# Splitting the weighted tile of a wide expert layer one tile ahead instead of two, in the last stage of a three-block kernel

## The chip, the cores and the metric

The kernel runs on one core of a Trainium2 chip. The number compared is the device time of one execution in microseconds (us). Before the change three runs gave 1961.78, 1959.87 and 1960.33 us, median 1960.33.

The core has a matrix engine (TensorE, PE in the rows; its loading of the stationary operand is listed apart as PEld), a vector engine (VectorE, DVE), an activation engine (ScalarE, ACT), GpSimd (POOL), and SyncE (SP), which here only issues the transfers of the weight stream. Each engine runs its own instructions strictly in the order written and waits on counting semaphores for the others.

## The reference

The reference is two transformer layers and a third block. The change touches only the last part of that third block, a layer of 16,384 experts (128 x 128), of which each token picks 16 for each of 8 heads:

```python
def _peer(h, w_q, subkeys, w_down, w_up):
    def body(hblk):
        ...
        eidx = jnp.take_along_axis(cidx, tj, axis=-1)
        w = jax.nn.softmax(tv, axis=-1)
        u = w_down[eidx]
        a = jax.nn.gelu(jnp.einsum('btd,btpkd->btpk', hblk, u).astype(jnp.float32))
        vv = w_up[eidx]
        return jnp.einsum('btpk,btpkd->btd', (w * a).astype(hblk.dtype), vv)
```

After it come a gated residual addition and a final RMS normalisation.

## The kernel before

The kernel computes all experts densely, since with 256 tokens nearly every tile of experts is wanted. The experts are cut into 128 tiles of 128. For each tile a *down* product gives 128 expert activations for 256 tokens, a GELU and the routing weights turn them into one row `WA[:, j, :]` (128 x 256), and an *up* product multiplies that row by the tile's 128 x 1024 up-weights and adds the result into four PSUM banks (2 halves of the tokens, `t`, by 2 halves of the model width, `g`).

Every fp32 product is done as three rounded products (`mm3`, lines 223 to 225): high x high, high x low, low x high, each operand having been split into a high part (a rounded copy) and a low part (the rest). In an up product the row of `WA` is the stationary operand and the weight piece the moving one, so a tile is 4 x 3 = 12 matmuls of 128 x 512.

Weights come as a stream of 529 pieces of 512 KB. SyncE loads piece q into `ring[q % 3]`. `split(q)` (lines 194 to 204) makes its high part on ScalarE (`wh`, line 201) and its low part on VectorE (`wl`, line 203). ScalarE waits there until the piece three earlier has been used by TensorE (`s_used`), as both share a buffer; VectorE waits for ScalarE (`s_high`); TensorE waits for VectorE (`s_low`). The piece's last matmul raises `s_used`.

The row of `WA` is split in the same way by `parts(u, ...)` on VectorE alone: `wah` (line 1847), then `wal` (line 1849), into one of three buffers (`u % 3`). `up` waits at its head for the parts of its own tile (line 1853, semaphore `weighted_parts`), then for `s_low`. Inside the loops TensorE's sequencer waits for `weighted_parts` on a register instruction that stands ahead of the first matmul (line 208); outside them the first matmul itself waits.

The order of work is written out by hand. The last part has four stages: 36 down products with the routing beside them on other engines, 64 down products with the routing matrices, 28 *pairs* (down of tile u + 100, up of tile u), and then the stage of the change: the 100 tiles 28 to 127, of which only the up product is left. Tile 28 + v (v = 0 to 99) is piece q2 + v there. `last_tile(v)` issues three things in this order: `parts` of a later tile on VectorE, `up` of the own tile on TensorE, `split` of the piece three ahead on ScalarE and VectorE. The first 6 tiles are written out, 84 run in a loop with 6 tiles in its body (`Fori`, line 1906), then `row_of` (line 1909) makes a gate row with 8 small VectorE instructions (line 1173), two fp32 matmuls (line 1176) and two ScalarE copies, and the last 10 tiles are written out.

In `last_tile` `parts` works two tiles ahead (`u + 2`), and waits until the tile three before that one, `u - 1`, has been multiplied. A call ahead of the stage does tile 29, and the pairs did tile 28.

Of the kernel before, what the change touches and what calls it, by code (L numbers as in the profile page):

```python
# [52 lines left out]
NE = 128  # L53
# [5 lines left out]
LEAD = FIRST + ROUTES  # L59
# [57 lines left out]
def build(nc, a, out):  # L117
# [76 lines left out]
    def split(q, i=None, low=V):  # L194

        s, rounds = (0, 0) if i is None else (i * BODY, i * (BODY // RING))
        slot = q % RING
        C.wait_ge(landed[slot], rounds * 16 + 16 * (q // RING + 1))
        if q >= AHEAD:
            C.wait_ge(s_used, s + (q - AHEAD + 1))  # L200
        C.activation(wh[q % AHEAD][:, :], ring[slot][:, :], ACT.Copy).then_inc(s_high, 1)  # L201
        low.wait_ge(s_high, s + (q + 1))
        low.tensor_tensor(wl[q % AHEAD][:, :], ring[slot][:, :], wh[q % AHEAD][:, :],  # L203
                          ALU.subtract).then_inc(s_low, 1)
# [1625 lines left out]
    def tile_row(j, n):  # L1830
        return WA[:, j, :] if isinstance(n, int) else WA[:, bass.ds(n + j, 1), :].rearrange("p a t -> p (a t)")
# [11 lines left out]
    def parts(u, n, used, s):  # L1843

        if used is not None:
            V.wait_ge(s_used, s + used)
        V.tensor_copy(wah[u % 3][:, :], tile_row(u, n)).then_inc(s_parts, 1)
        V.wait_ge(s_parts, n * 2 + (2 * u + 1))
        V.tensor_tensor(wal[u % 3][:, :], tile_row(u, n), wah[u % 3][:, :], ALU.subtract).then_inc(s_parts, 1)  # L1849

    def up(q, s, u, n):

        T.wait_ge(s_parts, n * 2 + (2 * u + 2))
        plain = isinstance(n, int)

        def products(h, l):
            for t in range(NT):
                ts = slice(t * P, (t + 1) * P)
                for g in range(2):
                    gs = slice(g * HALF, (g + 1) * HALF)  # L1860
                    last = mm3(bank[2 * g + t][:, :], (wah[u % 3][:, ts], wal[u % 3][:, ts]), (h[:, gs], l[:, gs]),
                               plain and u == 0, plain and u == NE - 1)
            return last
        piece_ops(q, s, products)
# [26 lines left out]
    q2 = q1 + 2 * (NE - LEAD)  # L1891

    def last_tile(v, i):
        n = 0 if i is None else i * BODY
        u, q = NE - LEAD + v, q2 + v
        if i is not None or u + 2 < NE:
            parts(u + 2, n, q, n)
        up(q, n, u, n)
        if i is not None or q + AHEAD < pieces:
            split(q + AHEAD, i)  # L1900

    V.wait_ge(s_weighed, NE - LEAD)
    parts(NE - LEAD + 1, 0, q2 - 2, 0)
    for v in range(BODY):
        last_tile(v, None)
    with nc.Fori(1, LEAD // BODY - 1, engines=(ENG.PE, ENG.Activation, ENG.DVE)) as i:
        for v in range(BODY):
            last_tile(v, i)
    ga2, ga2_done = row_of(WA[:, 16:20, :].rearrange("p j t -> p (j t)"),
                           WA[:, 12:16, :].rearrange("p j (a n) -> p (j a) n", a=2), 5 * KD)  # L1910
    for v in range((LEAD // BODY - 1) * BODY, LEAD):
        last_tile(v, None)
# [180 lines left out]
```

## Time and profile before

| | |
|---|---|
| median of three runs | 1960.33 us |
| the profiled execution: its time, its span | 1961.78 us, 1960.5 us |
| what lies around the span | 1.3 us |
| TensorE busy / VectorE / ScalarE / GpSimd | 90% / 65% / 46% / 14% |
| mean granted TensorE clock | 0.949 |
| the stage of the change | 1659.5 to 1947.4 us, 100 tiles |

The profile shows one execution. Busy shares are averages over very different stages, so they are read for the stage that matters, from about 1660 us on. A row of the timeline gives start and duration in us; what stands in square brackets is how long the engine had been idle before it and which instruction ended that. Matmuls overlap, so the pace of TensorE is the distance between two starts and not a duration.

### The profile page before, as it was taken

To read this page: it belongs to the slowest core of one execution; us is meant where nothing else is said; L and a number is where in the kernel's file an instruction comes from. 1 tells how busy PE (TensorE), PEld (TensorE's weight loads), DVE (VectorE), ACT (ScalarE), POOL (GpSimd) and SP (SyncE) were. 2 spreads that over 40 slices of the span, in tenths; PEclk is the share of its full clock that TensorE was granted. 3 is DMA by queue.
4 is the path that set the end of the run, shared out by engine and by line. 5 is a ranking of instruction groups with operands and counts; after the bars stand their busy time and mean duration, and the time that the engine had idled before them with its cause. 6 is when DMAs were issued, how large, how long until landed. Compare 5 with 4: busy or idle time off the path is not lost. (4 is left out here: it accounts for less than half of the span.)

```text
span 1960.5 us, 30857 instructions
## 1 busy us (share of the span) xinstructions
PE 1759.0 (90%) x10814; PEld 1553.0 (79%) x10814; DVE 1280.5 (65%) x2259; ACT 901.8 (46%) x1568; POOL 273.6 (14%) x168
## 2 busy tenths in 40 slices
PE   7767999888888999769677998899999999999996
PEld 6645999677768998658556998899999998888884
DVE  4455566665676566655566799477787656666665
ACT  4543444345444443434534443577775444333332
POOL 0112000030112000211120689400000000000000
PEclk9978999999997999889878999999999999999998
DMA  7512556746553557435302444444444555555552
GB/s 264 203 43 91 172 182 227 244 150 221 177 187 110 182 182 279 139 104 191 122 5 86 162 162 150 140 141 140 140 141 146 187 183 183 191 184 190 184 190 97
DMA packets 85595, 317.41 MB, mean 162 GB/s; under 512 B 9536, under 2 KB 9808, under 8 KB 84864
## 3 DMA queue, kind: packets, MB, share of 16 engines
q1 hardware_dynamic: 76464, 278.43, 43.2%
q10 hardware_dynamic: 7776, 26.50, 3.8%
q0 software_dynamic: 1264, 11.25, 1.5%
q8 instruction: 58, 0.95, 0.2%
q14 instruction: 33, 0.27, 0.0%
HBM read 315.08 MB, written 1.05 MB: 161 GB/s over the span
## 5 line engine op out<-in xcount | busy, mean ns | idle before, releaser
L201 ACT ACTIVATE wh<-ring 128x1024 fp32r<-128x1024 f32 x529 | 559.6, 1059 | 805.1 <-PE bank L225 747.2
L203 DVE TENSOR_TENSOR wl<-ring,wh 128x1024 fp32r<-128x1024 f32 x477 | 587.1, 1233 | 502.2 <-ACT wh L201 501.7
L223 PE MATMUL bank<-xh,wh 128*128 128x256 f32 x2008 | 584.7, 291 | 25.2 <-DVE xl L327 9.0
L224 PE MATMUL bank<-xl,wh 128*128 128x256 f32 x2008 | 574.4, 286 | 0.0
L225 PE MATMUL bank<-xh,wl 128*128 128x256 f32 x2008 | 573.8, 286 | 0.0
L223 PEld LDWEIGHTS bank<-xh,wh 128*128 128x128 f32 x2008 | 391.5, 195 | 33.6 <-issue 9.5
L224 PEld LDWEIGHTS bank<-xl,wh 128*128 128x128 f32 x2008 | 391.9, 195 | 1.2
L225 PEld LDWEIGHTS bank<-xh,wl 128*128 128x128 f32 x2008 | 391.3, 195 | 0.0
L223 PE MATMUL bank<-wh,wa_high 128*128 128x512 f32 x512 | 203.5, 398 | 2.8 <-issue 2.1
L224 PE MATMUL bank<-wl,wa_high 128*128 128x512 f32 x512 | 202.4, 395 | 0.0
L225 PE MATMUL bank<-wh,wa_low 128*128 128x512 f32 x512 | 202.2, 395 | 0.0
L223 PE MATMUL bank<-wh,xh 128*128 128x512 f32 (+1 forms) x336 | 135.3, 403 | 18.0 <-DVE wl L203 13.8
L203 POOL TENSOR_TENSOR wl<-ring,wh 128x1024 fp32r<-128x1024 f32 x52 | 143.6, 2777 | 29.1 <-ACT wh L201 29.0
L224 PE MATMUL bank<-wl,xh 128*128 128x512 f32 (+1 forms) x336 | 132.7, 395 | 0.0
L225 PE MATMUL bank<-wh,xl 128*128 128x512 f32 (+1 forms) x336 | 132.6, 395 | 0.0
L223 PEld LDWEIGHTS bank<-wh,wa_high 128*128 128x128 f32 x512 | 96.4, 188 | 25.9 <-issue 2.8
L225 PEld LDWEIGHTS bank<-wh,wa_low 128*128 128x128 f32 x512 | 96.2, 188 | 23.4
L224 PEld LDWEIGHTS bank<-wl,wa_high 128*128 128x128 f32 x512 | 96.2, 188 | 22.1 <-issue 0.5
L142 POOL DMA_DIRECT2D ring<-in_g_final x1 | 0.6, 576 | 684.3 <-DVE wl L203 684.3
L223 PEld LDWEIGHTS bank<-wh,xh 128*128 128x128 f32 x336 | 65.5, 195 | 34.9 <-DVE wl L203 14.7
L1748 ACT ACTIVATE onehot_j<-onehot_j,route_w 128x128 f32<-128x128 f32 x256 | 81.5, 397 | 3.4 <-DVE onehot_j L1740 3.4
L225 PEld LDWEIGHTS bank<-wh,xl 128*128 128x128 f32 x336 | 65.3, 194 | 13.6
(434 smaller groups left out, 2238.1 us busy)
## 6 DMA issues: line engine op xcount, KB each, us to landing
ring<-in_stream SPq DMA_DIRECT2D x529, 512.0 KB, 3.3
ada<-in_w_ada ACTq DMA_DIRECT2D x48, 512.0 KB, 4.2
rows<-in_rows POOLq DMA_DIRECT2D x2, 2560.0 KB, 11.6
con<-in_early POOLq DMA_DIRECT2D x1, 2078.0 KB, 10.0
x_feature_major<-in_x_fm ACTq DMA_DIRECT2D x4, 256.0 KB, 7.9
x<-in_x_tm POOLq DMA_DIRECT2D x1, 1024.0 KB, 8.2
weighted<-in_subkeys POOLq DMA_DIRECT2D x1, 1024.0 KB, 5.2
out<-weighted SPq DMA_DIRECT2D x2, 512.0 KB, 2.7
```

The costliest lines, as they stand in the source:

```text
L142: engine.dma_start(dst, src).then_inc(sem, 16)
L201: C.activation(wh[q % AHEAD][:, :], ring[slot][:, :], ACT.Copy).then_inc(s_high, 1)
L203: low.tensor_tensor(wl[q % AHEAD][:, :], ring[slot][:, :], wh[q % AHEAD][:, :], ALU.subtract).then_inc(s_low, 1)
L223: T.matmul(o, left[0], right[0], start=start, stop=False, skip_group_check=True)
L224: T.matmul(o, left[0], right[1], start=False, stop=False, skip_group_check=True)
L225: return T.matmul(o, left[1], right[0], start=False, stop=stop, skip_group_check=True)
L1748: last = C.activation(row, row, ACT.Copy, scale=wT[:, TB * g + k:TB * g + k + 1])
```

## The change

`last_tile` now splits the parts of the next tile (`u + 1`) rather than of the one after (`u + 2`). The row's buffer was then last read by tile `u - 2`, so the wait on `s_used` asks for one piece less. In the first two tiles that reader belongs to the pairs, which use up two pieces a tile, and the count is written out for them. The call of `parts` for tile 29 ahead of the stage goes, as `last_tile(0)` makes it.

```diff
     def last_tile(v, i):
         n = 0 if i is None else i * BODY
         u, q = NE - LEAD + v, q2 + v
-        if i is not None or u + 2 < NE:
-            parts(u + 2, n, q, n)
+        if i is not None or u + 1 < NE:
+
+            used = q - 1 if i is not None or v >= 2 else q2 - 2 * (2 - v) + 2
+            parts(u + 1, n, used, n)
         up(q, n, u, n)
         if i is not None or q + AHEAD < pieces:
             split(q + AHEAD, i)
 
     V.wait_ge(s_weighed, NE - LEAD)
-    parts(NE - LEAD + 1, 0, q2 - 2, 0)
     for v in range(BODY):
         last_tile(v, None)
```

On VectorE, at the head of the stage (lines with `+` are new, with `-` gone; `wa_high2`, `wa_low2` are the parts of tile 29, `wa_high0` and `wa_low0` those of tile 30, `wa_high1` and `wa_low1` of tile 31; `wl0`, `wl1`, `wl2` are the low parts of the pieces three, four and five after the stage's first):

```order
 L1847 CAST wa_high2<-weighted 128x256
 L1849 TENSOR_TENSOR wa_low2<-weighted,wa_high2 128x256
+L203 TENSOR_TENSOR wl0<-ring0,wh0 128x1024
 L1847 CAST wa_high0<-weighted 128x256
 L1849 TENSOR_TENSOR wa_low0<-weighted,wa_high0 128x256
-L203 TENSOR_TENSOR wl0<-ring0,wh0 128x1024
+L203 TENSOR_TENSOR wl1<-ring1,wh1 128x1024
 L1847 CAST wa_high1<-weighted 128x256
 L1849 TENSOR_TENSOR wa_low1<-weighted,wa_high1 128x256
-L203 TENSOR_TENSOR wl1<-ring1,wh1 128x1024
+L203 TENSOR_TENSOR wl2<-ring2,wh2 128x1024
```

The two parts of tile 30 stood ahead of the first `wl`; now they stand behind it, and so on for each later tile: every pair of parts has moved behind one more `wl`.

On VectorE again, at the end of the stage (`wa_high2` and `wa_low2` are here the parts of tile 125, the next two pairs those of tiles 126 and 127; `wl0` is the low part of the stream's last piece, `wl2` of the one before):

```order
 L1847 CAST wa_high2<-weighted 128x256
 L1849 TENSOR_TENSOR wa_low2<-weighted,wa_high2 128x256
-L203 TENSOR_TENSOR wl2<-ring2,wh2 128x1024
+L203 TENSOR_TENSOR wl0<-ring0,wh0 128x1024
 L1847 CAST wa_high0<-weighted 128x256
 L1849 TENSOR_TENSOR wa_low0<-weighted,wa_high0 128x256
-L203 TENSOR_TENSOR wl0<-ring0,wh0 128x1024
 L1847 CAST wa_high1<-weighted 128x256
 L1849 TENSOR_TENSOR wa_low1<-weighted,wa_high1 128x256
```

The parts of tile 126 now follow the low part of the last piece, where they followed that of the piece before, and those of tile 127 come at once behind them. On TensorE, ScalarE and the queue of SyncE nothing changes its place, and the number of VectorE operations on data is the same.

## Rows read from the trace of the kernel before

**Rows 1.** Window; busy us (count): PE, PEld, DVE, ACT, POOL; clock, DMA share, GB/s

```profile
1664.00:1911.00 247.00, 247.00 (x1060) 198.87 (x1059) 164.15 (x265) 93.29 (x88) 0.00 (x0) 1.00 0.57 187
```

**Rows 2.** Waits, 1664 to 1911 us: total us, times, longest us

```profile
ACT wh L201 <- PE bank L225: 153.0, 88, 1.7
DVE wl L203 <- ACT wh L201: 81.1, 89, 1.2
```

**Rows 3.** The chain that ended last, by line, 1664 to 1911 us

```profile
by line: PE bank L223 33.4%; PE bank L225 33.3%; PE bank L224 33.3%
```

**Rows 4.** Timeline, one tile of the loop: start, duration, engine, line, [idle before]

```profile
1799.32 0.40 PE L225 MATMUL bank<-wh,wa_low 128*128 128x512 f32 x1
...
1799.56 0.40 PE L223 MATMUL bank<-wh,wa_high 128*128 128x512 f32 x1
1799.75 1.06 ACT L201 ACTIVATE wh<-ring 128x1024 fp32r<-128x1024 f32 x1 [1.74 <-PE bank L225]
...
1800.85 1.23 DVE L203 TENSOR_TENSOR wl<-ring,wh 128x1024 fp32r<-128x1024 f32 x1 [0.91 <-ACT wh L201]
...
1801.99 0.29 DVE L1847 CAST wa_high<-weighted 128x256 fp32r x1
...
1802.31 0.43 DVE L1849 TENSOR_TENSOR wa_low<-weighted,wa_high 128x256 fp32r<-128x256 f32 x1
1802.36 0.40 PE L223 MATMUL bank<-wh,wa_high 128*128 128x512 f32 x1
1802.55 1.06 ACT L201 ACTIVATE wh<-ring 128x1024 fp32r<-128x1024 f32 x1 [1.74 <-PE bank L225]
```

**Rows 5.** Timeline, head of the stage, where TensorE waited for `parts`

```profile
1658.38 0.40 PE L225 MATMUL bank<-wh,wa_low 128*128 128x512 f32 x1
...
1658.97 0.43 DVE L1849 TENSOR_TENSOR wa_low<-weighted,wa_high 128x256 fp32r<-128x256 f32 x1
1659.45 0.50 PE L223 MATMUL bank<-wh,wa_high 128*128 128x512 f32 x1 [0.68 <-DVE wa_low L1849]
1659.79 0.40 PE L224 MATMUL bank<-wl,wa_high 128*128 128x512 f32 x1
...
1662.12 0.40 PE L225 MATMUL bank<-wh,wa_low 128*128 128x512 f32 x1
1662.36 0.40 PE L223 MATMUL bank<-wh,wa_high 128*128 128x512 f32 x1
...
1662.61 1.06 ACT L201 ACTIVATE wh<-ring 128x1024 fp32r<-128x1024 f32 x1 [2.69 <-PE bank L225]
```

**Rows 6.** Timeline, VectorE in a feed-forward loop, wait on a register instruction

```profile
206.87 0.29 DVE L1026 CAST h_high<-h_full 128x256 fp32r<-128x256 f32 x1
...
207.20 0.43 DVE L1028 TENSOR_TENSOR h_low<-h_full,h_high 128x256 fp32r<-128x256 f32 x1
```

**Rows 7.** Timeline, behind the loop: the gate row and the tiles after it

```profile
1913.98 1.65 DVE L1173 TENSOR_SCALAR weighted<-keep,mod 128x128 f32<-128x128 f32 x8
...
1922.26 1.06 ACT L201 ACTIVATE wh<-ring 128x1024 fp32r<-128x1024 f32 x1 [1.77 <-PE bank L225]
```

**Rows 8.** A window of the down products, and a stalled matmul start there

```profile
1206.00:1216.00 10.00, 8.01 (x65) 7.61 (x64) 9.93 (x3) 4.00 (x6) 10.00 (x4) 1.00 0.38 120
...
1218.98 0.38 PE L223 MATMUL bank<-xh,wh 128*128 128x256 f32 x1 [1.25 <-POOL wl L203]
...
1219.21 0.28 PE L224 MATMUL bank<-xl,wh 128*128 128x256 f32 x1
```

**Rows 9.** Windows and timeline in the first block, TensorE at its two clock levels

```profile
132.00:134.00 2.00, 2.00 (x7) 1.36 (x5) 1.26 (x3) 1.28 (x2) 0.00 (x0) 0.51 0.00 0
134.00:136.00 2.00, 2.00 (x10) 1.19 (x9) 1.86 (x4) 0.52 (x1) 0.00 (x0) 1.00 0.00 0
...
132.46 1.49 PE L820 MATMUL bank<-sb_l,con 128*128 128x384 f32 x2
...
134.97 0.91 PE L820 MATMUL bank<-sb_l,con 128*128 128x384 f32 x2
```

## The prediction

> **What bounds the kernel now.** I read the busy time by windows first, to see whether TensorE has any slack in the stage that changes. It has none: in the 247 us from 1664 to 1911 us its row shows 247 us busy, at a granted clock of 1.00, which is the 2.4 GHz level [rows 1]. The list of waits of the same stretch names only two waiters, ScalarE for a used piece and VectorE for ScalarE's high part; TensorE is not in it [rows 2]. The chain that ended last is matmuls and nothing else [rows 3]. So here every microsecond by which TensorE starts a tile late reaches the end of the program, and nothing that VectorE saves is worth anything. The question is only whether VectorE still delivers the stationary operand in time.
>
> The timeline of one tile gives all the distances [rows 4]. A tile's first matmul starts at 1799.56 and the next tile's at 1802.36, 2.80 us apart for 12 matmuls, 0.233 each. The last matmul of the tile before starts at 1799.32; ScalarE, released by its end, starts the high part of the piece three ahead at 1799.75, that is 0.19 after the tile boundary. VectorE starts the low part (`wl`) at 1800.85, the cast of `parts` at 1801.99 and its subtraction at 1802.31, ending at 1802.74. That is 3.04 us from ScalarE's start to an operand that TensorE can use, if its wait takes the 0.05 that it took at the head of the stage, where the subtraction ended at 1659.40 and the matmul started at 1659.45 [rows 5].
>
> **The change part by part.** *The parts stand one tile later on VectorE.* Nothing runs longer on VectorE and its period stays the tile's. Before, the subtraction that ended at 1802.74 was for the tile after the one that starts at 1802.36, and so 2.4 us early. Now it is for the very tile that wants to start at 1802.36, and is 0.38 us late, 0.43 with the wait. That stall is new and lies on TensorE, which has no slack.
>
> How it repeats: let A(v) be the start of tile 28 + v. Tile v + 2 needs its parts; VectorE reaches them only behind the `wl` of the piece v + 3, this waits for ScalarE, and ScalarE for the end of tile v. So A(v+2) cannot be before A(v) + the length of tile v + 0.19 + 3.04. It is a loop over two tiles, and the tile between them runs without a stall, because its parts were made one step earlier. A tile that starts after a stall is longer than 2.80: its first weight load is no longer hidden. At the head of the stage the first matmul starts at 1659.45 and the second at 1659.79, 0.34 apart instead of 0.233, and the next tile starts at 1662.36, so it takes 2.91 [rows 5]. A stall in the down products shows the same 0.11: 0.23 between the first two starts, where 256 columns otherwise come every 0.12 [rows 8]. I take 0.11.
>
> Two tiles then take 2.91 + 0.19 + 3.04 = 6.14 us against 5.60 now: 0.54 more, of which 0.43 is the stall and 0.11 the exposed load. Whether the stall falls on every second tile, or half of it on each, is equal in the sum.
>
> How often: tile 28 waits at its head for the pairs' parts as before, and tile 29 has its parts early. Tiles v = 2, 4, ... 88 stall, 44 times, up to the gate row. Behind it tile v = 90 is free (its parts stand ahead of the 8 gate instructions for which TensorE waits anyway [rows 7]), 92, 94, 96 and 98 stall, and 99 does not. 48 times 0.54 is 25.9 us.
>
> *Small terms.* Outside the loop ScalarE starts later behind the last matmul: 1662.61 against a boundary of 1662.36, 0.25 instead of 0.19 [rows 5], and 1922.26 after the gate row [rows 7] with the same lag. Seven stalls (v = 2, 4, 6 and the last four) hang on such a start: 7 x 0.06 = 0.4 us. Inside the loop TensorE's sequencer waits for the parts on a register instruction and issues the first matmul behind it. The trace shows no such wait on TensorE that blocks. The nearest rows are VectorE's in a feed-forward loop: the subtraction, which waits that way, starts 0.33 after the cast [rows 6], against 0.32 where the instruction waits itself [rows 4]. So 0.01 by the nearest row; between nothing and 0.10 (half of ScalarE's whole lag behind a matmul, 0.19, as an upper end) I take the row: 42 x 0.01 = 0.4 us, with 4.2 kept as the upper end.
>
> *What is free.* The call that did tile 29 ahead of the stage goes and the same work comes with tile 28: no instruction more. At the head the parts of tile 30 no longer precede the first `wl`, but that one waited for ScalarE's part, which starts only at 1662.61 [rows 5]. The looser wait on `s_used` gives nothing, since the `wl` just ahead on VectorE already stands behind a later use. The stream's loads follow the `wl`, now slower: 512 KB per 3.07 us is 171 GB/s where the stage moves 187 [rows 1], so no transfer becomes late. The gate row's 8 VectorE instructions at 1913.98 are released as before.
>
> *Sum.* 25.9 + 0.4 + 0.4 = 26.7 us. The profiled execution took 1961.78 us (span 1960.5 and 1.3 around it), so 1988.5 by it; it is the slowest of the three runs, and on the median of 1960.33 this is **1987.0 us**.
>
> *The pace of the matmuls.* The row shows 0.233 us per 512 columns at clock 1.00, in an unbroken stream [rows 4]. By 2.4 GHz alone 512 columns are 0.213 us. If a short rest let the next tiles run at that, a tile would be 12 x 0.213 = 2.56 (2.67 behind a stall) and two tiles 2.67 + 3.23 = 5.90: 0.30 more instead of 0.54, 48 x 0.30 = 14.4 us, 1975.6 with the small terms. Against it: behind the stall at 1659.45 the starts from 1659.79 to 1662.12 are 10 steps in 2.33 us, so 0.233 again [rows 5]. The Trainium skill (TensorE: Matmul & The Clock Gate, "Back-to-back issue gap") states 215.7 ns between isolated warm matmuls of 512 columns and about 131 ns in a sustained stream; this case's rows show neither, and the measurement decides.
>
> **The rivals.** *A, the exposed load costs nothing.* If TensorE could load the first weights before the low parts are there, each pair costs 0.43: 20.6 + 0.8 = 21.4, **1981.8**. For it: the cast is done 0.4 us before the subtraction. Against it: the semaphore count asks for both, and both stalls seen pay 0.11 [rows 5, 8].
>
> *B, the register wait on TensorE is dear.* 0.10 per stall in the loop: **1991**. For it: it is the only wait on this path that no row shows. Against it: rows 6.
>
> *C, the matmul pace rises after a rest*: **1976**, as above.
>
> *D, the clock falls.* 48 rests of TensorE, in the record some 0.27 us each (0.43 less the 0.17 by which a matmul's end trails the next start). If they brought the half level (1.2 GHz) to a quarter of the tiles, each would take at least 1.49 / 0.91 = 1.6 times as long by the rows at the two levels [rows 9]: 24 x 1.8 = 43 us, up to 24 x 2.8 = 67 where the time doubles, so about 2030 to 2055. Against it: in the down products TensorE is busy 8.01 of 10 us, with rests like the 1.25 us ahead of 1218.98, and keeps 1.00 [rows 8]; here it would be busy about 96%, with rests a fifth as long. The Trainium skill ("A second HAM failure mode: psum-queue depth-cycling", TensorE: Matmul & The Clock Gate) tells of a kernel whose frequent micro-idles between groups of matmuls made the clock swing between its two levels; that rule would make this rival the result, and rows 8 speak against it.
>
> *E, not slower.* VectorE is idle 0.91 us ahead of each `wl` [rows 4], and the cast and subtraction take about 0.75. If the looser wait let the parts of the next tile run in that gap, ahead of the `wl`, TensorE would never wait: **1960**, no change. It decides at 0.43 us: the way from ScalarE's start to the parts must shrink from 3.04 to 2.61. For it is that gap; against it is the order of VectorE's program, in which the parts of tile v + 2 stand behind the `wl` of piece v + 3, and an engine takes no instruction ahead of another.
>
> **How the numbers follow.** Forecast 0.80, A 0.07, B 0.05, C 0.02, D 0.03, E 0.03. A measurement of this kernel can tell 0.2%, 3.9 us, from no change. Faster has no mechanism here: 0.01, taken from E, and 0.02 for within 0.2%; slower 0.97. The range goes from just under A to just above B, 1981 to 1992, which leaves out C, D and E.
>
> **What would show it.** In the changed profile's stage: TensorE starts tiles 2.91 and 3.23 us apart in turn (or 3.07 each); it now appears in the list of waits, first matmul for the `parts` subtraction, about 47 times and some 13 us in all; its busy share is about 96%, the clock still 1.00, the transfer rate about 171 GB/s; the loop's 90 tiles end near 1936 instead of 1911.7; the rest is unchanged, and the 10 last tiles give 2.4 us more. No such wait on TensorE would make the prediction wrong at its root; tiles with 0.233 between their first two starts speak for A, a distance over 0.05 between the subtraction's end and the matmul for B, a clock under 1.00 for D.

## The result and the profile after

The changed kernel is slower: 1991.82 us (median of 4 runs, 1986.82 to 1992.25) against 1960.1 us (4 runs, 1955.97 to 1961.78), a ratio of 1.016 with a 95% interval of 1.0137 to 1.0182. The forecast was 1987.0 us in a range of 1981 to 1992.

The median lies 0.2 us below the upper end of that range, an end set by rival B and not by the forecast's own sum.

Its profiled execution took 1994.71 us, its span is 1993.4 us. The page of the profile hardly tells what happened: TensorE's share falls from 90% to 89%.

```profile
PE 1774.5 (89%) x10814; PEld 1547.9 (78%) x10814; DVE 1279.4 (64%) x2259; ACT 901.5 (45%) x1568; POOL 273.3 (14%) x168
```

The window of the stage does. It answers to [rows 1]; the columns are busy us by engine, then clock, DMA share and GB/s:

```profile
1664.00:1911.00 247.00, 233.39 (x958) 173.58 (x956) 147.64 (x239) 83.72 (x79) 0.00 (x0) 1.00 0.50 169
```

In 247 us TensorE is busy 233.4 instead of 247, the clock is still 1.00, and the stream is down from 187 to 169 GB/s, which is the slower tiles and not their cause: the list of waits names no transfer. The waits, from 1664 to 1940 us, answer to [rows 2] (total us, times, longest):

```profile
ACT wh L201 <- PE bank L225: 182.6, 89, 2.7
DVE wl L203 <- ACT wh L201: 107.8, 89, 1.9
PEld bank L223 <- DVE wl L203: 32.8, 42, 0.8
PE bank L223 <- DVE wa_low L1849: 15.4, 44, 0.4
```

TensorE is in the list now: 44 times its first matmul of a tile waited, 0.35 us each, for the subtraction of `parts`. The row above it, for the weight load of the same instruction, names `wl`. That is the releaser of the piece's low part, for which the matmul waits too; it had long been done, and the sequencer had been held one instruction earlier, at the wait for the parts. The chain that ended last answers to [rows 3]:

```profile
by line: PE bank L223 19.1%; issue 17.9%; ACT wh L201 17.3%; PE bank L225 15.4%; PE bank L224 15.0%; DVE wa_low L1849 6.9%; DVE wa_high L1847 4.7%; DVE wl L203 2.4%; DVEq L1847 0.7%; DVEq L1848 0.6%; ACTq L200 0.0%
```

Where it was three lines of matmuls it is now matmuls for about half, and for the rest ScalarE's high part (17.3%), `wl`, the cast and the subtraction. The "issue" share is mostly `wl` at work: the chain in order of time (start, length, what) books only its first piece to its line, and the rest as issue up to the cast, for which nothing is waited:

```profile
1804.04 0.05 DVE wl L203
...
1804.32 0.86 issue
...
1805.94 0.12 issue
```

The 0.12 us behind the subtraction are the wait on TensorE. So the chain runs once through ScalarE and VectorE for every tile that it spends on TensorE. One turn of this loop, two tiles long, in the timeline:

```profile
1799.55 1.06 ACT L201 ACTIVATE wh<-ring 128x1024 fp32r<-128x1024 f32 x1 [1.74 <-PE bank L225]
1799.85 0.50 PE L223 MATMUL bank<-wh,wa_high 128*128 128x512 f32 x1 [0.34 <-DVE wa_low L1849]
...
1802.75 0.40 PE L223 MATMUL bank<-wh,wa_high 128*128 128x512 f32 x1
1802.95 1.06 ACT L201 ACTIVATE wh<-ring 128x1024 fp32r<-128x1024 f32 x1 [2.34 <-PE bank L225]
...
1804.04 1.22 DVE L203 TENSOR_TENSOR wl<-ring,wh 128x1024 fp32r<-128x1024 f32 x1 [1.51 <-ACT wh L201]
...
1805.18 0.28 DVE L1847 CAST wa_high<-weighted 128x256 fp32r x1
...
1805.50 0.42 DVE L1849 TENSOR_TENSOR wa_low<-weighted,wa_high 128x256 fp32r<-128x256 f32 x1
...
1806.06 0.49 PE L223 MATMUL bank<-wh,wa_high 128*128 128x512 f32 x1 [0.34 <-DVE wa_low L1849]
1806.39 0.39 PE L224 MATMUL bank<-wl,wa_high 128*128 128x512 f32 x1
```

Tiles start at 1799.85, 1802.75 and 1806.06: 2.90 without a stall in between, then 3.31. The two take **6.21 us** instead of 5.60. ScalarE starts 0.20 behind the tile boundary, as in [rows 4]. From there to the matmul at 1806.06 it is 3.11 us. The subtraction ends at 1805.92 and the matmul starts 0.14 later. The first two matmuls of the stalled tile are 0.33 apart, as in [rows 5].

At the head of the stage, ahead of the loop, the same way ends differently:

```profile
1668.96 0.42 DVE L1849 TENSOR_TENSOR wa_low<-weighted,wa_high 128x256 fp32r<-128x256 f32 x1
...
1669.44 0.49 PE L223 MATMUL bank<-wh,wa_high 128*128 128x512 f32 x1 [0.33 <-DVE wa_low L1849]
```

End at 1669.38, start at 1669.44: 0.06 only.

The stage as a whole, from the first matmul of tile 28 to the end of the last matmul of tile 127:

```profile
1663.24 0.50 PE L223 MATMUL bank<-wh,wa_high 128*128 128x512 f32 x1 [0.67 <-DVE wa_low L1849]
...
1979.90 0.40 PE L225 MATMUL bank<-wh,wa_low 128*128 128x512 f32 x1
```

That is 1980.30 - 1663.24 = 317.06 us. Before, it began at 1659.45 [rows 5] and ended with this row, at 1947.37, so it took 287.92:

```profile
1946.97 0.40 PE L225 MATMUL bank<-wh,wa_low 128*128 128x512 f32 x1
```

The stage is 29.1 us longer. The rest of the difference between the two profiled executions, 3.8 us, was there when the stage began (1663.24 against 1659.45), in code that is the same in both. I use the length of the stage as the measure below, since it repeats within 0.4 us where the time ahead of it does not.

### The profile page after: what moved, and what is told of

Same layout as the page of the kernel before. It is cut to its first block and busy times, and to the rows that moved or that the text cites. A ratio compares the mean times of both kernels' runs of the same rounds, so it can differ in the third digit from the quotient of the medians.

```text
span 1993.4 us, 30871 instructions
## 1 busy us (share of the span) xinstructions
PE 1774.5 (89%) x10814; PEld 1547.9 (78%) x10814; DVE 1279.4 (64%) x2259; ACT 901.5 (45%) x1568; POOL 273.3 (14%) x168
## 5 line engine op out<-in xcount | busy, mean ns | idle before, releaser
L223 PE MATMUL bank<-wh,wa_high 128*128 128x512 f32 x512 | 208.8, 408 | 19.5 <-DVE wa_low L1849 17.4
L203 POOL TENSOR_TENSOR wl<-ring,wh 128x1024 fp32r<-128x1024 f32 x52 | 143.4, 2775 | 29.2 <-ACT wh L201 29.2
```

What stands on the lines that cost most here:

```text
L223: T.matmul(o, left[0], right[0], start=start, stop=False, skip_group_check=True)
```

## The experiments

Theory: the parts of a tile lie on a loop over two tiles (TensorE's tile, ScalarE's high part, VectorE's `wl` and `parts`), and what makes the kernel slower is how much this loop exceeds two tiles of matmuls. Rivals: a fixed cost per tile of the new order or counts; a load on VectorE as such; a threshold; part of the loss from the stages ahead. All stage lengths are taken from the profiles as above; times are medians, and the kernel before, run beside them on the same chip, had a median of 1961.23 us (changed again, half of the low part, two waits, late wait) and 1960.19 us (the others).

**The changed kernel again.** No edit.

> The changed kernel as it is, beside the kernel before on one chip. Theory (a loop over two tiles: 2.90 + 0.20 + 3.11 = 6.21 us for two tiles against 5.60, 48 times 0.61): 29.3 us over the kernel before, so about 1989, in every round. Rival (part of the 31.7 us seen so far comes from the stages ahead of the change): 31 to 33 us over before, with the stage itself at 29.

1989.17 us, ratio 1.0118 (1.0075 to 1.0161). Its stage took 316.70 us, 28.8 over 287.92, as the first time. The whole difference of the medians, 27.9 us, is within 1 us of the stage's. It began the stage at 1657.91 us, earlier than the kernel before in its profile. So the 31.7 us of the first comparison was 29 of the stage, and the rest did not come again; it is no more than the uncertainty of medians over a few runs, and the rival that the stages ahead lose time has nothing left to explain.

**Half of the low part.** The stage's `split` makes the low part for 512 columns only.

```diff
-        low.tensor_tensor(wl[q % AHEAD][:, :], ring[slot][:, :], wh[q % AHEAD][:, :],
+        low.tensor_tensor(wl[q % AHEAD][:, 0:cols], ring[slot][:, 0:cols], wh[q % AHEAD][:, 0:cols],
                           ALU.subtract).then_inc(s_low, 1)
...
-            split(q + AHEAD, i)
+            split(q + AHEAD, i, cols=512)
```

> The changed kernel, but in its last stage the low part of each weight piece is made for 512 of 1024 columns (the rest keeps older values). Theory: the stall is the way through VectorE; wl becomes some 0.54 us shorter, the way from ScalarE's start to the operand 2.57 instead of 3.11 us, two tiles may take 2.80 + 0.20 + 2.57 = 5.57, under the 5.60 of the matmuls, so no stall: 1960 to 1962. Rival (one tile ahead is dear for another reason, in the waits and counts or the order on TensorE): stays at about 1990.

1963.5 us, ratio 0.9996 (0.997 to 1.0023): the loss is gone although the parts are still one tile ahead. The stage took 291.16 us. The order, the counts and the waits are all those of the changed kernel, so the rival of a fixed cost falls. But the stage is not back at 287.92; 3.2 us are left, where the theory had none. The timeline of two tile boundaries shows them (PEld is the weight load):

```profile
1800.10 0.40 PE L223 MATMUL bank<-wh,wa_high 128*128 128x512 f32 x1
...
1802.33 0.42 DVE L1849 TENSOR_TENSOR wa_low<-weighted,wa_high 128x256 fp32r<-128x256 f32 x1
...
1802.67 0.40 PE L225 MATMUL bank<-wh,wa_low 128*128 128x512 f32 x1
1802.88 0.19 PEld L223 LDWEIGHTS bank<-wh,wa_high 128*128 128x128 f32 x1 [0.25 <-issue]
1802.90 0.47 PE L223 MATMUL bank<-wh,wa_high 128*128 128x512 f32 x1
...
1803.21 0.39 PE L224 MATMUL bank<-wl,wa_high 128*128 128x512 f32 x1
...
1805.13 0.43 DVE L1849 TENSOR_TENSOR wa_low<-weighted,wa_high 128x256 fp32r<-128x256 f32 x1
...
1805.68 0.19 PEld L223 LDWEIGHTS bank<-wh,wa_high 128*128 128x128 f32 x1 [0.18 <-issue]
1805.78 0.41 PE L223 MATMUL bank<-wh,wa_high 128*128 128x512 f32 x1
...
1806.02 0.39 PE L224 MATMUL bank<-wl,wa_high 128*128 128x512 f32 x1
```

The subtraction ends at 1802.75, ahead of the tile's turn at 1802.90, and no stall is recorded on TensorE's matmuls. Yet the weight load starts only at 1802.88, 0.13 behind the subtraction and 0.02 ahead of its matmul, and the next matmul is 0.31 behind instead of 0.23. At the next boundary the subtraction ends at 1805.56 and the load starts at 1805.68, 0.10 ahead of its matmul, and the next matmul is 0.24 behind: next to nothing is lost, although in the unbroken stream a load starts with the matmul before, 0.23 ahead. The other boundaries of this run fit: loads that start 0.10 to 0.12 ahead lose at most 0.01, those at 0.05 lose about 0.05, those at 0.02 to 0.03 lose 0.07 to 0.09, and behind a real stall it is 0.11. So in this run the load had to start about 0.10 us ahead of its matmul, less than half the 0.23 between two matmuls. Counted so the loop comes out: 2.80 for the tile, 0.20, 2.45 from ScalarE's start to the end of the subtraction (1800.30 to 1802.75), 0.13 and 0.10 are 5.68, and two tiles take 1805.78 - 1800.10 = 5.68, 0.08 over 5.60. From about 1700 us on the loss is often spread over both tiles, 0.06 to 0.08 a pair, and 48 pairs make the 3.2 us.

**Three quarters of the low part.** As above with 768 columns.

```diff
-            split(q + AHEAD, i)
+            split(q + AHEAD, i, cols=768)
```

> The changed kernel, in whose last stage the low part of each weight piece is made for 768 of 1024 columns (the rest keeps older values). Theory: wl to cast takes 0.88 instead of 1.14 us, two tiles 5.94 instead of 6.21, the stage 288 + 48 x 0.34 = 304 us, about 1977. Rival (a threshold: the loss comes whole or not at all): the stage at 291 or at 317.

1979.38 us, ratio 1.0121 (1.0095 to 1.0146), the stage 304.88 us against 304 expected. The loss follows the length of the way through VectorE; it does not come whole or not at all.

**More work on VectorE, with two tiles ahead and with one.** One added instruction per tile of the stage, ahead of its parts; the same line in both kernels.

```diff
+        V.tensor_tensor(WA[:, 20 + 2 * (u % 3):22 + 2 * (u % 3), :].rearrange("p a t -> p (a t)"), x[:, 0, 0:HALF], x[:, 1, 0:HALF], ALU.add)
```

> The kernel before (two tiles ahead), with one more VectorE instruction per tile of the last stage, a 128 x 512 addition whose result nobody reads, ahead of the tile's parts: about 0.62 us each, 62 us in all. Theory (with two tiles ahead the parts are 2.4 us early and VectorE has 0.91 us of rest per tile, so nothing waits for it): no change, 1960 to 1962, the stage 288 us as before. Rival (VectorE's load itself slows the stage): +10 us or more.

> The changed kernel (one tile ahead) with the same added instruction. Theory (the parts lie on a loop over two tiles that now sets the pace): two tiles take 6.21 + 0.62 = 6.83 us, 48 times 0.62 = 30 us over the changed kernel, about 2020, the stage 347 instead of 317 us. Rival (the loss is a fixed cost per tile): unchanged, about 1990; a loop over one tile only: twice as much, 2050.

In the kernel before: 1961.22 us, ratio 1.0017 (1.0002 to 1.0033), the stage 287.90 us against 287.92, while VectorE's busy time in the window went from 164 to 216 us:

```profile
1664.00:1911.00 247.00, 245.88 (x1054) 197.64 (x1052) 216.50 (x353) 93.93 (x89) 0.00 (x0) 1.00 0.57 187
```

(TensorE's 245.88 instead of 247.00 is the rest ahead of the gate row: the stage began 1.8 us earlier here, at 1657.62, and the window takes in 1.1 us of that rest.) The stage has no part in what the ratio shows above 1. In the changed kernel: 2017.91 us, ratio 1.0293 (1.0278 to 1.0308), the stage 345.98 us, 29.1 more than without the instruction:

```profile
1803.78 0.69 DVE L1896 TENSOR_TENSOR weighted<-x 128x512 f32<-128x512 f32 x1
...
1804.38 0.28 DVE L1847 CAST wa_high<-weighted 128x256 fp32r x1
...
1804.70 0.43 DVE L1849 TENSOR_TENSOR wa_low<-weighted,wa_high 128x256 fp32r<-128x256 f32 x1
1805.26 0.49 PE L223 MATMUL bank<-wh,wa_high 128*128 128x512 f32 x1 [0.78 <-DVE wa_low L1849]
```

The addition at 1803.78 puts the cast 0.60 later, and with it the matmul at 1805.26; 48 times 0.60 is 28.8 us. With two tiles ahead 60 us of VectorE cost nothing, with one tile ahead half of them reach the end: once per loop, and the loop is two tiles. A loop over one tile would have made it about 60, and a mere load on VectorE is ruled out by the first of the two.

**Two waits instead of one.** In the stage TensorE waits for the high part ahead of the tile and for the low part ahead of the third matmul, the first that reads it.

```diff
-        T.wait_ge(s_parts, n * 2 + (2 * u + 2))
+        T.wait_ge(s_parts, n * 2 + (2 * u + (1 if last else 2)))
...
         T.matmul(o, left[0], right[1], start=False, stop=False, skip_group_check=True)
+        if between:
+            between()
         return T.matmul(o, left[1], right[0], start=False, stop=stop, skip_group_check=True)
```

(`between` is the wait for `2 * u + 2`, given to the first `mm3` of a tile.)

> The changed kernel, but in the last stage TensorE waits for the high part alone ahead of a tile's first matmul, and for the low part ahead of the third, the first that reads it. Theory: the operand is ready 0.45 us earlier, two tiles take 2.91 + 0.20 + 2.66 = 5.77 instead of 6.21: 48 times 0.17 = 8 us over before, about 1968 (1962 if the first weight load is then hidden). Rival (the second wait, inside the tile, empties TensorE's queue and costs what the first one saves): 1980 or more.

1967.71 us, ratio 1.0012 (0.9981 to 1.0042), the stage 295.06 us: 7.1 over before, 8 expected.

```profile
1800.48 0.41 PE L223 MATMUL bank<-wh,wa_high 128*128 128x512 f32 x1
...
1802.91 0.29 DVE L1849 CAST wa_high<-weighted 128x256 fp32r x1
...
1803.23 0.43 DVE L1851 TENSOR_TENSOR wa_low<-weighted,wa_high 128x256 fp32r<-128x256 f32 x1
1803.33 0.49 PE L223 MATMUL bank<-wh,wa_high 128*128 128x512 f32 x1
...
1803.66 0.39 PE L224 MATMUL bank<-wl,wa_high 128*128 128x512 f32 x1
1803.89 0.40 PE L227 MATMUL bank<-wh,wa_low 128*128 128x512 f32 x1
...
1806.22 0.41 PE L223 MATMUL bank<-wh,wa_high 128*128 128x512 f32 x1
```

The first matmul now follows the cast (ending at 1803.20) instead of the subtraction (1803.66) and starts at 1803.33; the third, at 1803.89, comes without a gap. Two tiles take 1806.22 - 1800.48 = 5.74. Most of the loss goes by taking 0.45 us out of the loop on TensorE's side, and the one extra wait per tile costs nothing that shows.

**The late wait on the matmul itself.** In the stage the waits for the piece's low part and for the parts change places, so that in the loop the register instruction takes the early one.

```diff
-            piece_ops(q, s, products)
+            T.wait_ge(s_low, s + (q + 1))
+            T.wait_ge(s_parts, n * 2 + (2 * u + 2))
+            products(wh[q % AHEAD], wl[q % AHEAD]).then_inc(s_used, 1)
```

> The changed kernel, but in the last stage the two waits at a tile's head change places: first for the piece's low part (on the register instruction in the loop), then for the tile's parts (on the first matmul itself). Theory: the 0.14 us between the subtraction's end and the matmul in the loop shrinks to the 0.05 seen outside it, 42 times 0.09 = 3.8 us less than the changed kernel, about 1988 where that has 1992. Rival (the 0.14 is the semaphore's or the end of the VectorE operation, whichever instruction waits): no change from the changed kernel.

1989.63 us, ratio 1.0128 (1.0076 to 1.0181): against 1989.17 of the changed kernel the medians tell nothing, 3 us is too little for them. The stage took 314.34 us, 2.4 to 2.7 less than the changed kernel's 316.70 and 317.06, in one profile.

```profile
1801.74 0.43 DVE L1849 TENSOR_TENSOR wa_low<-weighted,wa_high 128x256 fp32r<-128x256 f32 x1
...
1802.22 0.50 PE L223 MATMUL bank<-wh,wa_high 128*128 128x512 f32 x1 [0.28 <-DVE wa_low L1849]
...
1808.36 0.50 PE L223 MATMUL bank<-wh,wa_high 128*128 128x512 f32 x1 [0.28 <-DVE wa_low L1849]
```

The subtraction ends at 1802.17 and the matmul starts at 1802.22, 0.05 later, where it was 0.14; two tiles take 1808.36 - 1802.22 = 6.14 instead of 6.21. Ahead of the loop the same exchange does the opposite:

```profile
1672.55 0.43 DVE L1849 TENSOR_TENSOR wa_low<-weighted,wa_high 128x256 fp32r<-128x256 f32 x1
...
1673.13 0.47 PE L223 MATMUL bank<-wh,wa_high 128*128 128x512 f32 x1 [0.42 <-DVE wa_low L1849]
```

The subtraction ends at 1672.98 and the matmul starts 0.15 later, where in the changed kernel it was 0.06; tiles 30 and 32 and the last four stalls have it too, and their pairs take 6.26 where they took 6.20. So the 0.07 to 0.09 belongs neither to the semaphore nor to the end of VectorE's operation. It is paid when one of the two waits ahead of a matmul blocks and not the other: in the loop the one written first, outside it the one written second. It would fit both that the dear wait is the one on an instruction of its own, but these rows show distances and not where a wait sits. The sum fits the stage: 42 times 0.07 less, 2.9, and 6 times 0.06 more, 0.4, are 2.5 us less, found 2.4 to 2.7.

**A version below both.** In the kernel before TensorE rests and runs slowly around the gate row [rows 7]: it has been idle for 3.97 us when the matmuls of the gate row begin, and they take 3.68 us, at a granted clock of 0.50 from 1916 to 1919 us (a row of the timeline, then the window).

```profile
1915.69 3.68 PE L1176 MATMUL bank<-weighted,keep 128*128 128x512 f32 x4 [3.97 <-DVE weighted L1173]
...
1916.00:1919.00 3.00, 3.00 (x5) 1.18 (x4) 0.29 (x1) 0.00 (x0) 0.00 (x0) 0.50 0.29 113
```

In this run the gate row's matmuls come 3 tiles behind its VectorE instructions and its ScalarE copies 3 tiles behind those.

```diff
-    ga2, ga2_done = row_of(...)
+    for k in range(KD):
+        d_ = dve.did(V.tensor_scalar(dg[:, k, :], ident, mod[:, 5 * KD + k:5 * KD + k + 1], None, ALU.mult))
     for v in range((LEAD // BODY - 1) * BODY, LEAD):
+        if v == LEAD - 7:
+            pe.wait(d_, (act.sem, act.n))
+            ...
+        if v == LEAD - 4:
+            act.wait(b)
+            ...
         last_tile(v, None)
```

> The kernel before, with the gate row's work spread over the last ten tiles: its 8 small VectorE instructions stay behind the loop, its matmuls come 3 tiles later, its two copies on ScalarE 3 tiles after those. Theory: TensorE no longer rests about 4 us for them nor runs them at the half clock level; of the 7.65 us between the loop's last tile and the start of the next some 1.9 stay, 5.7 us less than before, about 1955.5. Rival (the fp32 matmuls cost the same anywhere, and a rest comes elsewhere): less than 2 us.

1954.37 us, ratio 0.9972 (0.996 to 0.9984), 0.3% faster than the kernel before; the stage 281.98 us, 5.9 less, 5.7 expected.

```profile
1916.68 0.40 PE L225 MATMUL bank<-wh,wa_low 128*128 128x512 f32 x1
1916.92 1.88 PE L1917 MATMUL bank<-weighted,keep 128*128 128x512 f32 x4
```

```profile
1916.00:1919.00 3.00, 3.00 (x11) 1.82 (x10) 2.06 (x4) 1.06 (x1) 0.00 (x0) 1.00 0.79 277
```

The four passes of the gate row take 1.88 us at clock 1.00, right behind a tile's last matmul, where they took 3.68 us behind the rest.

| kernel | expected stage | stage | median |
|---|---|---|---|
| before | | 287.92 | 1960.1 |
| changed, first and second profile | 314.6 | 317.06, 316.70 | 1991.82, 1989.17 |
| changed, half of the low part | 288 | 291.16 | 1963.5 |
| changed, three quarters | 304 | 304.88 | 1979.38 |
| before, more on VectorE | 288 | 287.90 | 1961.22 |
| changed, more on VectorE | 347 | 345.98 | 2017.91 |
| changed, two waits | 296 | 295.06 | 1967.71 |
| changed, late wait on the matmul | 313.3 | 314.34 | 1989.63 |
| before, gate row late | 282.2 | 281.98 | 1954.37 |

(The expected stage is 287.92 plus or minus the difference that stands in the prediction or the expectation.)

## Why the prediction was right, and which term was too small

*The bound and the mechanism.* TensorE had no slack, the parts came 0.4 us late for the very next tile, and the stall repeated once in two tiles. The list of waits, the two alternating distances and the two experiments with more work on VectorE show each of these. The count holds as well: 49 first matmuls of the stage have idle time ahead of them in the profile, one of which is tile 28's own that was there before, so 48. That the median of 1991.82 lies inside the range has luck in it. The forecast is 4.8 us too low; 2.4 of that is the term below, and the rest lies outside the stage and did not come again (the second comparison gives 27.9 us between the medians where the first gives 31.7).

*The way from ScalarE to the operand.* Forecast 3.04 with a wait of 0.05 and 0.01 more in the loop; measured 3.11. This is the step that failed in size: the price of the register wait on TensorE, taken as 0.01 from VectorE's row in a feed-forward loop [rows 6], was 0.07 in the pair of tiles with the places changed (6.21 against 6.14) and 0.08 to 0.09 in the distance from the subtraction's end (0.14 in the loop, 0.05 and 0.06 ahead of it). In the sum 42 x 0.01 = 0.4 us should have been 42 x 0.07 = 2.9, so 29.2 us instead of 26.7; the stage grew by 29.1 and 28.8. VectorE's row was the wrong neighbour: there the cast was still running while the wait was taken, and something of VectorE's own end may have hidden the instruction. That last reason is argued and not shown. Nearer rows were at hand in the trace of the kernel before, on TensorE itself:

```profile
184.52 2.36 DVE L327 TENSOR_TENSOR xl<-ln_tmp,xh 128x512 fp32r<-128x512 f32 x1 [0.44 <-ACT xh L321]
...
187.02 0.35 PE L223 MATMUL bank<-xh,wh 128*128 128x256 f32 x1 [1.82 <-DVE xl L327]
...
187.25 2.40 DVE L327 TENSOR_TENSOR xl<-ln_tmp,xh 128x512 fp32r<-128x512 f32 x1
...
189.71 0.58 PE L223 MATMUL bank<-xh,wh 128*128 128x256 f32 x1 [1.74 <-DVE xl L327]
```

The first matmul has two waits ahead of it, for the piece's low part and then for `xl`, and starts 0.14 behind the end of `xl` at 186.88; the second has the wait for `xl` alone and starts 0.06 behind its end at 189.65. They are no register waits, for this code stands outside the loops, but they are the same 0.14 and 0.06, and would have priced the term at 0.08. Rival B, with 0.10, was nearer the stage's 29.1 and 28.8 us (30.5 by its sum, against 26.7 forecast).

*The exposed weight load* is 0.11 at a stall, as forecast, and rival A falls with it: the first two starts of each of the 48 stalled tiles are 0.32 to 0.34 apart. What the prediction did not see is that a load which starts less than about 0.10 us ahead of its matmul is already late in part; that played no part in the changed kernel, but it left 3.2 us in the run with half of the low part.

*The small terms outside the loop.* From the gate row's first matmul to the end the stage grew by 2.37 us (1946.25 to 1980.30 after, 1915.69 to 1947.37 before), 2.4 forecast. Ahead of it the stage grew by 26.8 us where 24.3 were forecast, so all that the sum lacked lies there.

*The pace (rival C)* is 0.233 behind each stall. *The clock (rival D)* is 1.00 in every window of 20 us from 1665 to 1945 us, with 44 rests of 0.3 to 0.4 us in it; it falls only around the gate row, as in the kernel before. Here the trace goes with [rows 8]. The case of frequent micro-idles in the Trainium skill (TensorE: Matmul & The Clock Gate, "A second HAM failure mode: psum-queue depth-cycling") did not come about. *No loss (rival E)* is out: the cast stands behind `wl` in every timeline.

*What the text said would be seen.* The waits on the parts: some 13 us in 47, found 15.4 us in 44 up to 1940 us. TensorE busy 96%, found 94.5%. 171 GB/s, found 169. All three are off towards the longer stall.

## What to carry to other kernels

How many tiles ahead an operand is prepared decides over how many tiles the loop through the other engines is spread: one tile ahead makes a loop of two tiles, and such a loop costs nothing until it exceeds that many tiles of the bound engine, and then every bit of it on each turn. So before shortening a lookahead, add up the way once (release, copy, the work queued ahead on the same engine, wait, first load) and compare; here 6.14 and 5.60 decided. Where the loop is too long, wait for only what the next instruction reads, and look in the trace at how far behind the releasing operation the matmul starts: of two waits ahead of it one costs 0.05 us and the other 0.14, and the order in which they are written decides which, one way in the loop and the other way outside it.

## What the runs showed of the hardware that was not expected

With two waits ahead of a matmul the one that blocks costs 0.05 or 0.14 us from the end of VectorE's operation to the matmul, by its place. In the loop the wait written first was the dear one (0.14, and 0.05 with the two exchanged), outside the loop the one written second (0.15 in the same run, 0.14 in the kernel before at 187.02 us, against 0.06).

A weight load costs nothing while it starts 0.10 us or more ahead of its matmul, though in the unbroken stream it starts 0.23 ahead; at 0.02 ahead it cost 0.08 us, with no idle time in the matmul rows. In the loop, where the load starts 0.13 behind the end of VectorE's operation, an operand that is finished 0.15 us ahead of its matmul is therefore late.

The stage of the same code repeats within 0.4 us between executions, while the time at which it begins, behind 1650 us of identical code, lay between 1656.42 and 1666.87 us over the profiles of this study. For a change in one stage, the stage's own length in the trace tells more than a few medians.
